# Expert items of a mixture-of-experts stage joined into one sequence of equal groups

**Trace summary.** How to read it: one execution, slowest core, us unless ns; L and a number is a source line. 1 busy time by engine, 2 the same in 40 slices (tenths; PEclk the granted TensorE clock), 3 DMA queues, 4 the chain that set the end, 5 groups by cost and what they waited for, 6 DMA issues and landing times.

```text
span 1861.8 us, 28152 instructions
## 1 busy us (share of the span) xinstructions
PE 1792.7 (96%) x10629; PEld 1579.2 (85%) x10629; DVE 1435.9 (77%) x1320; ACT 1069.8 (57%) x872; POOL 142.8 (8%) x153
## 2 busy tenths in 40 slices
PE   5999999999989999899999999999999999999987
PEld 5989999999989899788788788788787887887876
DVE  5774776556678656588888888888988888888885
ACT  3324554334543255477677676676776776776763
POOL 3101220000231022100000000000000000000002
PEclk9999999999999989899999999999999999999998
DMA  9544455665655445299899899999998998999950
GB/s 293 187 159 153 147 179 168 189 194 145 206 176 178 151 131 172 79 359 371 301 365 369 299 368 340 324 367 339 339 370 302 366 368 299 368 345 321 377 204 24
DMA packets 278296, 483.58 MB, mean 260 GB/s; under 512 B 7952, under 2 KB 126944, under 8 KB 278236
## 3 DMA queue, kind: packets, MB, share of 16 engines
q1 hardware_dynamic: 275159, 473.06, 72.7%
q0 software_dynamic: 2880, 9.56, 1.9%
q10 hardware_dynamic: 196, 0.11, 0.0%
HBM read 476.83 MB, written 5.87 MB: 259 GB/s over the span
## 4 chain that ended last, share of the span: by engine, by line
PE 83%; DVE 8%; ACT 4%; issue 3%; DMA 1%; POOL 0%; DVEq 0%; SPq 0%; ACTq 0%; POOLq 0%
PE PS L1619 10%; PE PS L1622 10%; PE PS L1623 10%; PE PS L1493 10%; PE PS L1497 9%; PE PS L1496 9%; PE PS L1511 6%; PE PS L1514 6%; PE PS L1515 6%; DVE wlo L1169 3%; ACT whi L743 3%; PE PS L1473 1%; PE PS L1523 1%; PE PS L1714 1%; PE PS L1740 1%
## 5 line engine op out<-in xcount | busy, mean ns | idle before, releaser
L1169 DVE TENSOR_TENSOR wlo<-raw,whi 128x2048 fp32r<-128x2048 f32 x450 | 1038.0, 2308 | 265.7 <-ACT whi L743 259.1
L743 ACT ACTIVATE whi<-raw 128x2048 fp32r<-128x2048 f32 x450 | 861.3, 1917 | 412.9 <-PE PS L1619 196.1
L1619 PE MATMUL PS<-xh,whi 128*128 128x264 f32 x1280 | 374.5, 293 | 20.3 <-DVE xl L1175 16.5
L1622 PE MATMUL PS<-xl,whi 128*128 128x264 f32 x1280 | 369.2, 288 | 0.0
L1623 PE MATMUL PS<-xh,wlo 128*128 128x264 f32 x1280 | 368.7, 288 | 0.0
L1493 PE MATMUL PS<-whi,xh 128*128 128x512 f32 x896 | 356.0, 397 | 1.4 <-DVE wlo L1169 0.7
L1497 PE MATMUL PS<-whi,xl 128*128 128x512 f32 x896 | 350.0, 391 | 0.0
L1496 PE MATMUL PS<-wlo,xh 128*128 128x512 f32 x896 | 349.2, 390 | 0.0
L1619 PEld LDWEIGHTS PS<-xh,whi 128*128 128x128 f32 x1280 | 247.9, 194 | 22.6 <-issue 8.3
L1622 PEld LDWEIGHTS PS<-xl,whi 128*128 128x128 f32 x1280 | 248.3, 194 | 0.3
L1623 PEld LDWEIGHTS PS<-xh,wlo 128*128 128x128 f32 x1280 | 246.6, 193 | 0.0
(11 more groups left out here) (264 smaller groups left out, 1720.8 us busy)
## 6 DMA issues: line engine op xcount, KB each, us to landing
raw<-in_w_exp_gu SPq DMA_DIRECT2D x224, 1024.0 KB, 5.3
raw<-in_w_exp_down SPq DMA_DIRECT2D x112, 1024.0 KB, 5.3
raw<-in_w_in SPq DMA_DIRECT2D x44, 1024.0 KB, 5.1
raw<-in_w_dense_gu SPq DMA_DIRECT2D x28, 1024.0 KB, 5.1
raw<-in_w_dense_down SPq DMA_DIRECT2D x16, 896.0 KB, 5.2
raw<-in_w_o SPq DMA_DIRECT2D x8, 1024.0 KB, 5.0
raw<-in_w_ple_gate SPq DMA_DIRECT2D x8, 1024.0 KB, 6.4
scr<-in_state_ret POOLq DMA_DIRECT2D x8, 512.0 KB, 5.0
```

The costliest lines, as they stand in the source:

```text
L743: nc.scalar.activation(whi[:, c % CAST, :], raw[:, c % RAW, :], ACT.Copy).then_inc(hi_done, 1)
L1169: v.tensor_tensor(wlo[:, c % CAST, :], raw[:, c % RAW, :], whi[:, c % CAST, :].bitcast(F32), ALU.subtract).then_inc(lo_done, 1)
L1619: ins = mm(out, wh, ah, start=first, stop=False)
L1622: mm(out, wh, al, start=False, stop=False)
```

**Starting point.**

- median of three runs: 1861.88 us
- profiled execution: time, and span of its trace: 1861.8 us both
- TensorE busy, share of span: 1792.7 us, 96%
- VectorE busy: 1435.9 us, 77%
- ScalarE busy: 1069.8 us, 57%
- bytes moved, mean rate: 483.58 MB, 260 GB/s
- chain that ended last, TensorE's share: 83%

**Task.**

```python
def swiglu(h, w_gu, w_down):
    g, u = jnp.split(h @ w_gu, 2, axis=-1)
    return (jax.nn.silu(g) * u) @ w_down

def moe(h, w_router, w_gu, w_down):
    logits = (h @ w_router).astype(jnp.float32)
    top_v, top_i = lax.top_k(logits, TOP_K)
    top_w = jax.nn.softmax(top_v, axis=-1)
    gates = jnp.sum(jax.nn.one_hot(top_i, N_EXPERTS) * top_w[..., None], axis=-2)
    out = jnp.zeros_like(h)
    for e in range(N_EXPERTS):
        out = out + gates[:, e:e + 1] * swiglu(h, w_gu[e], w_down[e])
    return out
```

**Modification.** The items become one sequence of equal groups across their borders. The first four `up` chunks stand ahead of all items. Each item then has six groups (0: `first`, 1: `second`, 2 to 4 in a loop, 5: `fetch`), and a `boundary` group joins the next item's first four `up` chunks with the last two `down` chunks of this one. The gather of the next item moves into its sixth group, between the two gate chunks, the table of scales (`table`) and the turned operands follow in that group; the scatter is spread over groups 0 and 1. The last item has a body of its own, without gather, and ends with two `down` chunks. The order of the weight loads follows the same sequence. `passes[0, 1]` holds the number of items less two. TensorE's part:

```diff
@@ -1532,68 +1596,88 @@
                     mm(out, yh[:, 128 * j:128 * j + 128], selT, start=True, stop=False)
                     mm(out, yl[:, 128 * j:128 * j + 128], selT, start=False, stop=True).then_inc(scat_ready, 1)
 
-            def rest(c, turns, m, first):
-
-                turn(m - 1)
-                pe.wait_ge(aa_done, m)
-                up(c + 2, 0, 3, turns)
-                up(c + 2, 1, 3, turns, u_rdy)
-                pe.wait_ge(aTl_done, m)
-                down(c + 4, turns, first, False)
-
-            def item(it, before):
-                t0 = it * MOE_TURNS
-                back = (lambda tiles: scatter(before, tiles)) if before is not None else (lambda tiles: None)
-                pe.wait_ge(gh_done, it * 2 + 2)
-                pe.wait_ge(gl_done, it * 2 + 1)
-                up(b, 0, 2, t0)
-                pe.wait_ge(gl_done, it * 2 + 2)
-                up(b, 1, 2, t0, g_ready)
-                if before is not None:
-                    pe.wait_ge(yl_done, before * 2 + 2)
-                    pe.wait_ge(selT_done, it)
-                back((0, 1))
+            def table(it):
 
                 for i in range(3):
                     ins = mm(PS[:, 7, 0:2 + ITEMS], sel[:, i, :].bitcast(F32), rg[:, i, :], start=i == 0, stop=i == 2)
                 ins.then_inc(table_ready, 1)
-                up(b + 2, 0, 3, t0)
-                back((2, 3))
-                up(b + 2, 1, 3, t0, u_rdy)
-                back((4, 5))
-                pe.wait_ge(sg_done, it * 7 + 1)
-                up(b + 4, 0, 2, t0)
-                back((6, 7))
+
+            def turn_sel(it):
 
                 pe.wait_ge(slot_gate, it + 1)
                 for i in range(3):
                     ins = mm(PS[:, 7, 128 + TT * i:128 + TT * i + TT], sel[:, i, :], idr[0:TT, 0:TT], start=True, stop=True)
                 ins.then_inc(selT_ready, 1)
-                up(b + 4, 1, 2, t0, g_ready)
-                rest(b + 4, t0, it * 7 + 1, True)
-                with pe.Fori(0, 5) as j:
-                    pe.wait_ge(sg_done, it * 7 + 2 + j)
-                    up(b + 10, 0, 2, t0 + j)
-                    up(b + 10, 1, 2, t0 + j, g_ready)
-                    rest(b + 10, t0 + j, it * 7 + 2 + j, False)
-                after(pe, scat_taken, it * 8)
-                gather(it + 1)
-                turn(it * 7 + 6)
-                turn_operands(it + 1)
-                pe.wait_ge(aTl_done, it * 7 + 7)
-                down(b + 40, t0, False, True)
-
+
+            def group(g, m, it=None, back=None, first=False, second=False, fetch=None, new=False, last=False):
+
+                c = b + 4
+                if new:
+                    pe.wait_ge(gh_done, fetch * 2 + 2)
+                    pe.wait_ge(gl_done, fetch * 2 + 2)
+                after(pe, sg_done, m)
+                up(c, 0, 2, g)
+                if fetch is not None and not new:
+                    after(pe, scat_taken, (fetch - 1) * 8)
+                    gather(fetch)
+                up(c, 1, 2, g, g_ready)
+                turn(m - 1)
+                if first and back is not None:
+                    pe.wait_ge(yl_done, back * 2 + 2)
+                    pe.wait_ge(selT_done, back + 1)
+                if back is not None:
+                    scatter(back, (4 * second, 4 * second + 1))
+                if fetch is not None and not new:
+                    pe.wait_ge(selT_done, fetch)
+                    table(fetch)
+                up(c + 2, 0, 3, g)
+                if back is not None:
+                    scatter(back, (4 * second + 2, 4 * second + 3))
+                up(c + 2, 1, 3, g, u_rdy)
+                if second:
+                    turn_sel(it)
+                if fetch is not None and not new:
+                    turn_operands(fetch)
+                pe.wait_ge(aTl_done, m)
+                down(c + 4, g, first, last)
+
+            def item(it, back, fetch):
+
+                group(it * 7, it * 7 + 1, it, back, first=True)
+                group(it * 7 + 1, it * 7 + 2, it, back, second=True)
+                with pe.Fori(0, 3) as j:
+                    group(it * 7 + 2 + j, it * 7 + 3 + j)
+                group(it * 7 + 5, it * 7 + 6, fetch=fetch)
+
+            def boundary(it):
+
+                group(it * 7 + 6, it * 7 + 7, fetch=it + 1, new=True, last=True)
 
             pe.wait_ge(tokh_done, 6)
             pe.wait_ge(tokl_done, 6)
             gather(0)
             turn_operands(0)
             pe.wait_ge(routed, 1)
+            table(0)
             n = pe.value_load(passes[0:1, 0:1], min_val=1, max_val=3)
-            last = pe.value_load(passes[0:1, 1:2], min_val=NE - 1, max_val=ITEMS - 1)
-            item(0, None)
-            with pe.Fori(0, last) as before:
-                item(before + 1, before)
+            most = pe.value_load(passes[0:1, 1:2], min_val=NE - 2, max_val=ITEMS - 2)
+            last = most + 1
+            pe.wait_ge(gh_done, 2)
+            pe.wait_ge(gl_done, 1)
+            up(b, 0, 2, 0)
+            pe.wait_ge(gl_done, 2)
+            up(b, 1, 2, 0, g_ready)
+            up(b + 2, 0, 3, 0)
+            up(b + 2, 1, 3, 0, u_rdy)
+            item(0, None, 1)
+            boundary(0)
+            with pe.Fori(0, most) as before:
+                item(before + 1, before, before + 2)
+                boundary(before + 1)
+            item(last, most, None)
+            turn(last * 7 + 6)
+            pe.wait_ge(aTl_done, last * 7 + 7)
+            down(b + 4, last * 7 + 6, False, True)
             pe.wait_ge(yl_done, last * 2 + 2)
             scatter(last, range(KT), (5, 6, 2, 3, 4))
             pe.wait_ge(moe_done, 1)
```

VectorE's and ScalarE's part, cut to the order of the work in a group (`cast` makes the chunk two ahead; `back` is the previous item, `fetch` the next):

```diff
+            def group(g, m, it=None, back=None, first=False, second=False, fetch=None):
+
+                for s in range(6):
+                    if s == 0 and first and back is not None:
+                        outputs(back)
+                    if s == 2:
+                        lo(m - 1)
+                    if s == 4 and fetch is not None:
+                        turned(fetch)
+                    cast(b + 4 + s + AHEAD, g)
+                    if s == 4:
+                        product(m)
+                        if fetch is not None:
+                            dve.wait_ge(aa_done, m + 1)
+                            rescale(fetch)
+                    if s == 0 and fetch is not None:
+                        gathered(fetch)
+                    if back is not None and s in (1, 2):
+                        scattered(back, (4 * second + 2 * s - 2, 4 * second + 2 * s - 1))
+                    if s == 3 and first:
+                        if back is not None:
+                            dve.wait_ge(yl_done, back * 2 + 2)
+                        regate(it)
+                    if s == 5 and second:
+                        reselect(it)
...
+            def group(g, m, back=None, fetch=None):
+
+                for s in range(6):
+                    if s == 0 and back is not None:
+                        outputs(back)
+                    if s == 4 and fetch is not None:
+                        turned(fetch)
+                    cast(b + 4 + s + AHEAD, g)
+                    if s == 1:
+                        after(act, aa_done, m)
+                        gate(m)
+                        hi(m - 1)
+                    if s == 0 and fetch is not None:
+                        gathered(fetch)
...
```

More of the change, by code:

```diff
@@ L331, in ple_loads, with moe_views @@
                 load(b["pg"] + i, rows(A["w_ple_gate"][l], 8)[:, :, 256 * i:256 * i + 256], turns)
-        def moe_loads(sp, load, ps):
-            b = CB[1]["ffn"]
+        def moe_views():
             gu = A["w_exp_gu"].rearrange("o e (k p) n -> (o e) p k n", p=128)
             dn = A["w_exp_down"].rearrange("o e (k p) n -> (o e) p k n", p=128)
[L341 to L351, removed]
-                for s in range(4):
[L354 to L359, removed]
-                for s in range(2):
-                    down(b + 40 + s, s, 6, t0)
@@ new lines, in up, with down, moe_body_loads @@
+            def up(e, s, j):
+                src = gu[e, :, 4 * (s % 2):4 * (s % 2) + 4, ds(j * 512 + (s // 2) * DFF, 512)]
+                return src.rearrange("o p k n -> (o p) k n")
+            def down(e, s, j):
+                return dn[e, :, ds(j * 4 + 2 * s, 2), :].rearrange("o p k n -> (o p) k n")
+            return up, down
+        def moe_body_loads(sp, load, e, g0):
+            c = CB[1]["ffn"] + 4
+            up, down = moe_views()
+            with sp.Fori(0, 6) as i:
+                for s in range(4):
+                    load(c + s, up(e, s, i + 1), g0 + i)
+                for s in range(2):
+                    load(c + 4 + s, down(e, s, i), g0 + i)
@@ new lines, in moe_boundary_loads, with moe_pass_loads @@
+        def moe_boundary_loads(sp, load, done, ahead, g):
+            c = CB[1]["ffn"] + 4
+            up, down = moe_views()
+            for s in range(4):
+                load(c + s, up(ahead, s, 0), g)
```

(129 more changed lines are left out.)

**Forecast.** TensorE was taken to bound the expert stage. From 1861.9 us, 11.2 for the border waits and 2 for the last item came off and 2 for small waits was added: 1850.7 us, range 1844 to 1858.5 us.

**Outcome.** Change in run time: -1.2%.

The changed kernel takes 1838.43 us (median of four runs, 1836.83 to 1840.08) against 1862.97 us (1861.6 to 1864.33, four runs). The ratio is 0.9876 with a 95% interval of 0.9863 to 0.9889: 24.5 us less. The profiled execution took 1839.91 us, and its trace spans 1837.9 us; the trace of before spans 1861.8 us.

What follows compares the result with a forecast made beforehand.

Steps and rivals of the forecast that it cites:

- the two waits at each border: TensorE where items meet: 0.49 us before the last down projection, 1.10 us before scatter tiles after the second gate-and-up chunk pair.
- Both waits together: TensorE at item borders: if both waits go at all seven borders, 7 x 1.6 = 11.2 us are saved.
- whole item of 127.00 us: Expert stage before the change: TensorE busy 125.40 us of the item at granted clock 1.00, so 1.60 us idle.
- The scatter's wait: Before the scatter tiles, 1.10 us for VectorE's additions into x; spreading over two groups gives VectorE longer.
- the down projection's: Before the last down projection, 0.49 us for VectorE's low part; the next item's first up projection covers it.
- The last item saves 2 us net: Last item: ninth gather (2.93 us) and eight transposes (about 1 us) go, 2 us return as idle.
- 2 us are given back: Group six and the first group get extra work, mainly VectorE's; 2 us allowed for small waits in all.
- The other side: Three loaded groups per item: casts about 1 us late, some 24 us against 13 saved, 1873 us; slower: 0.07.
- DMA can feed a shorter item: DMA over the item: moves 344 GB/s against 372 in its quickest stretch, so a shorter item can be fed.

**Why the prediction was wrong in size and right in direction.**

The forecast was 1850.7 us with a range down to 1844 us; 1838.4 us was measured. 11.2 us were to be saved from 1861.9 us; 24.5 us were saved from 1862.97 us.

The main cause of the outcome: two waits of TensorE at each item border went, and each had cost more than the idle time recorded for it, 2.58 us an item together and not 1.6. The larger of them began with the next item's scale, which the change makes one group early. In the kernel before, ScalarE stood 3.6 us at the head of each item for a column of scales that VectorE copied late; it cast the next weights late, VectorE waited for them, and TensorE waited for VectorE. Moving the six matmuls that make this table of scales, and its copy, alone, in the kernel before, took an item from 128.14 to 125.64 us, where the whole change reaches 125.56 us, and the kernel from 1862.1 to 1840.3 us. The early scale is enough, but it isn't the only way: the changed kernel with the scale alone made late again took 126.57 us an item, so the rest of the change gives 1.57 of the 2.58 us without it. How that splits between joined borders and equal groups is not shown.

Point by point:

- *TensorE bounds the stage, and the two waits at each border are what can be had.* Right. Both went, and TensorE has no recorded idle in a period of the changed kernel (125.56 of 125.56 us). With the transposes of the product put back right before the last down projection, a recorded wait of 2.07 us cost 2.24 us an item or more.
- *Both waits together are worth 1.6 us an item, 11.2 us at seven borders.* This is the step that failed: it took the recorded idle for the price of the waits. 1.59 us was the recorded idle; the time that came back was 2.58 us an item, 18.1 us in all. Recorded idle counts from the modelled end of the last matmul, and that end (0.39 us after its start) lies beyond the point where the next one would have started (0.23 us). The wait of 1.10 us before the scatter shows it, in TensorE's timeline of the kernel before:

```profile
1175.64 0.39 PE L1497 MATMUL PS<-whi,xl 128*128 128x512 f32 x1
1177.13 0.39 PE L1532 MATMUL PS<-pl,xh 128*128 128x264 f32 x1 [1.10 <-DVE x L1080]
```

  From start to start that is 1.49 us, where 0.23 us is the pace. The scatter's matmuls behind the wait start slower too: the four of this pair of tiles take 0.68 us, against 0.48 us where the scale is early. The matmuls of the scatter and those just ahead of them, added up start to start, took 1.75 us less with the scale early, against 1.10 us recorded. The prediction's "whole item of 127.00 us" was also no item: its window had a guessed length, and the gathers are 128.14 us apart.
- *The scatter's wait goes because it is spread over two groups; the down projection's because an up projection stands before it.* Wrong for the first. The second holds for the changed kernel, but was not needed: the table's matmuls under that wait did the same. With the scatter dense again in the changed kernel the period was 125.61 us against 125.56. With the scatter alone spread in the kernel before, 127.42 us: TensorE waited at a chunk instead. In the kernel before, the early scale alone gave 1.84 us an item, and the table's six matmuls, put under the other wait, 0.66 us. The prediction took "VectorE's additions are late" as the cause and did not ask what VectorE had waited for.
- *The last item saves 2 us net.* Right: 2.17 us, as a gather and eight transposes went and a wait of 2.08 us stands where 0.49 us stood.
- *2 us are given back in small waits of the loaded groups.* Wrong: 0 us in the six periods that the trace has whole. VectorE's work by item (111.2 us) fits under TensorE's with the same total.
- *The other side, casts 1 us late in three groups.* It did not happen in the changed kernel. With the scale late again in the changed kernel, a late cast stopped TensorE once an item (0.73 us of recorded idle, 1.01 us of the period).
- *DMA can feed a shorter item.* Right: 351 GB/s in the shorter period, against 342 before.

With 18.1 us for the borders, 2.2 us for the last item, 0.6 us for the first and nothing given back, the sum from the starting point of the forecast is 1861.9 - 20.9 = 1841.0 us, already below the range. The two traces differ by 3.2 us more ahead of the expert stage, where the kernels do the same work. Over eight traces of eight kernels that share this part, the first gather starts between 767.5 and 773.5 us; part of the measured 24.5 us is thus not of the change, and how much of it in the medians stays open. A part of this scatter goes with TensorE's clock: in the stretches 100 to 150, 150 to 200 and 600 to 700 us the granted clock was 0.93, 0.97 and 0.93 in the trace of before, and 0.99, 0.94 and 0.95 in the trace of after. Why it differs there is not shown.

The Trainium skill, "Trainium Kernel Development and Optimization", section "Performance Expectations", calls matmul busy time a bad metric for how close a kernel is to what the hardware can do, as matmuls are pipelined. The trace agrees: TensorE was recorded busy for 126.56 of 128.15 us, and an item still had 2.58 us to give.

**What to carry to other kernels.**

Follow a wait back until an engine is found that waited for nothing: a column of 128 numbers, copied behind two casts, held up three engines in turn. Moving it, with its six matmuls placed under a second wait, gave nearly all that a rebuilt sequence gave. Before a restructure, try that one move alone in the old kernel. Price a wait on TensorE from start to start of its matmuls, and not by the recorded idle, and measure a period between two equal instructions.

**What the runs showed of the hardware.**

- In the changed kernel with the transposes put back right before the last down projection, a wait of 2.07 us on TensorE, once an item, was followed in four of six periods by about 3.5 us of matmuls that start 0.43 us apart instead of 0.23, with a granted clock of 0.61 and 0.54 in the windows there; this cost 1.58 us on top of the wait. TensorE had been recorded busy without a gap for the rest of the item ahead of it. The windows, around the wait at 1037.5 to 1039.6 us:

```profile
1038.00:1040.00 2.00, 0.38 (x2) 0.35 (x3) 1.49 (x2) 0.17 (x1) 0.00 (x0) 1.00 1.01 365
1040.00:1042.00 2.00, 2.00 (x7) 1.61 (x6) 0.00 (x0) 1.86 (x1) 0.00 (x0) 0.61 1.03 420
1042.00:1044.00 2.00, 2.00 (x6) 1.56 (x5) 1.91 (x1) 0.06 (x1) 0.00 (x0) 0.54 0.84 336
1044.00:1046.00 2.00, 2.00 (x10) 1.59 (x10) 1.04 (x2) 1.53 (x1) 0.00 (x0) 1.00 0.19 31
```

  These are the two levels, 2.4 and 1.2 GHz, with the change inside a window. The Trainium skill, "TensorE: Matmul & The Clock Gate", section "What's actually happening", says that a gate sets the share of clock pulses by how busy the engine has been, and that it knows these two levels alone. The trace agrees, with matmul starts 0.43 and 0.23 us apart. Waits of 0.49 and 1.10 us brought no such fall in any whole period of the kernel before (granted clock 1.00), nor did the wait of 2.08 us in the last item of the changed kernel in the 5.5 us of matmuls behind it (granted clock 1.00). What decides between the outcomes wasn't tried.
- At an unchanged clock the expert stage repeats to 0.06 us from item to item (128.09 to 128.15 us before), while the part ahead of it moved by 6 us between traces. A period inside a trace tells half a microsecond apart where the times of whole runs, 1857.47 to 1868.15 us over 19 runs of the kernel before, don't.
